# Moving the phase of the next block pair against the expert steps, and the place of the conv output, in a fused hybrid-mixer and PEER kernel

**Profiler page.** One profiled execution on the slowest core, in us unless ns is written; L12 is line 12 of the kernel. 1 busy time (PEld: TensorE's weight loads), 2 busy tenths in 40 slices (PEclk: granted clock), 3 DMA queues, 4 the chain that ended last, 5 costly groups with the idle time before them and its releaser, 6 DMA issues.

```text
span 3531.7 us, 31894 instructions
## 1 busy us (share of the span) xinstructions
PE 2850.3 (81%) x10300; PEld 1818.3 (51%) x10300; DVE 2698.1 (76%) x5568; ACT 965.6 (27%) x1920; POOL 1212.0 (34%) x1039
## 2 busy tenths in 40 slices
PE   8859887897878888698887988789786988866666
PEld 7647555464546646365454645457354664632222
DVE  2267878977798877978779787987779787697665
ACT  1112332224312242223322243123422234211111
POOL 0012343333433333333433334333333233334442
PEclk9779999898989999899898999889898999988888
DMA  3229999999999989999999999998999998989997
GB/s 146 119 77 375 386 414 395 374 400 363 396 384 391 364 344 380 365 390 378 421 403 367 398 392 408 385 371 344 359 399 374 375 378 312 404 329 397 421 421 322
DMA packets 181317, 1273.40 MB, mean 361 GB/s; under 512 B 21152, under 2 KB 21408, under 8 KB 30624
## 3 DMA queue, kind: packets, MB, share of 16 engines
q0 software_dynamic: 147456, 1073.81, 76.1%
q1 hardware_dynamic: 31392, 189.16, 13.2%
q10 hardware_dynamic: 2304, 8.39, 0.6%
HBM read 1262.89 MB, written 8.39 MB: 360 GB/s over the span
## 4 chain that ended last, share of the span: by engine, by line
PE 53%; DVE 23%; DMA 9%; issue 8%; ACT 6%; POOL 0%; ACTq 0%; DVEq 0%; POOLq 0%
PE acc L1195 22%; PE pD L971 9%; DVE ring L688 7%; DMA ring<-in_peer,idx 7%; PE pA L1160 5%; PE pA L1137 5%; PE pC L971 3%; DVE XB L663 2%; DMA wst<-in_w_all 2%; ACT L708 2%; DVE ar L436 1%; PE pD L978 1%; DVE ar L555 1%; PE pC L1118 1%; PE pA L1089 1%
## 5 line engine op out<-in xcount | busy, mean ns | idle before, releaser
L394 POOL DMA_INDIRECT ring<-in_peer,idx x1024 | 1209.6, 1181 | 2287.6 <-PE acc L1195 1889.4
L1195 PE MATMUL acc<-ring,diag 128*128 128x512 f32 x2540 | 1327.3, 673 | 423.1 <-ACT diag L931 395.3
L688 DVE CUSTOM_DVE_ANT_0 ring<-ring,H 128x1024 f32<-128x1024 f32 x1024 | 1232.2, 1223 | 212.5 <-DMA ring<-in_peer,idx 203.1
L1195 PEld LDWEIGHTS acc<-ring,diag 128*128 128x128 f32 x2540 | 532.1, 217 | 1079.7 <-issue 577.9
L663 DVE SCALAR_TENSOR_TENSOR XB<-ring,wgt,XB 128x1024 f32<-128x1024 f32 x389 | 499.9, 1285 | 23.4 <-DVE wgt L653 0.3
L920 ACT ACTIVATE gel<-dots 128x4 f32<-128x4 f32 x256 | 52.5, 205 | 1164.7 <-DVE dots L688 1163.9
L971 PE MATMUL pD<-hTx,wst 128*128 128x256 f32 x1344 | 318.0, 393 | 35.6 <-issue 24.7
L708 ACT ACT_TABLE_LOAD x261 | 334.9, 1283 | 7.9 <-POOL maskn L382 3.2
L931 ACT ACTIVATE diag<-ident,wgt 128x128 f32<-128x128 f32 x635 | 212.6, 392 | 389.3 <-DVE wgt L653 389.2
L971 PEld LDWEIGHTS pD<-hTx,wst 128*128 128x128 f32 x1344 | 261.2, 197 | 91.3 <-issue 41.8
L1160 PE MATMUL pA<-hTx,wst 128*128 128x256 f32 x896 | 206.6, 389 | 8.9 <-ACT hTx L876 8.9
(11 more groups left out here) (186 smaller groups left out, 2716.7 us busy)
## 6 DMA issues: line engine op xcount, KB each, us to landing
wst<-in_w_all SPq DMA_DIRECT2D x133, 1024.0 KB, 9.6
ring<-in_w_all SPq DMA_DIRECT2D x19, 1024.0 KB, 14.9
ring<-in_peer,idx POOLq DMA_INDIRECT x1024, 10.2
H<-in_norm SPq DMA_DIRECT2D x16, 512.0 KB, 13.9
ar<-in_x SPq DMA_DIRECT2D x8, 512.0 KB, 6.2
XB<-in_x SPq DMA_DIRECT2D x8, 512.0 KB, 8.7
stream<-XB ACTq DMA_DIRECT2D x8, 512.0 KB, 9.2
ar<-stream SPq DMA_DIRECT2D x8, 512.0 KB, 7.9
```

Of the source, the lines that this page charges most:

```text
L394: pool.indirect_dma_start(ring[:, s % RING, :], None, peer[:, :], bass.IndirectOffsetOnAxis(idx[:, n % 4, k:k + 1], 0)).then_inc(s_land[s ...
L688: dve.tensor_tensor_reduce(u, u, H[:, n % 3, :], 1.0, 0.0, ALU.mult, ALU.add, dots[:, k:k + 1]).then_inc(s_dot, 1)
L1195: mm = pe.matmul(acc[:, j * 512:(j + 1) * 512], diag[:, r % RD, :], ring[:, s % RING, D + j * 512:D + (j + 1) * 512], start=(k == 0), stop ...
```

**Old kernel.**

- median of 3 runs: 3540.4 us (3533.49 to 3547.81)
- the profiled execution: 3533.49 us, span 3531.7 us
- PE busy: 2850.3 us, 81%
- DVE busy: 2698.1 us, 76%
- ACT busy: 965.6 us, 27%
- POOL busy: 1212.0 us, 34%
- DMA: 1273.40 MB, mean 361 GB/s
- chain that ended last: PE 53%, DVE 23%, DMA 9%, issue 8%, ACT 6%

**Reference program.**

```python
def reference(x, norm1_w, w_in, ..., peer_w_q, peer_sub_keys, peer_u, peer_v, final_norm_w):
    for i in range(DEPTH):
        h = rmsnorm(x, norm1_w[i])
        x = x + hybrid_mixer(h, w_in[i], ssm_conv_w[i], ..., w_out[i])
        h = rmsnorm(x, norm2_w[i])
        x = x + peer_ffn(h, peer_w_q[i], peer_sub_keys[i], peer_u[i], peer_v[i])
    return rmsnorm(x, final_norm_w)

def hybrid_mixer(h, w_in, ...):
    proj = jnp.einsum('bsd,de->bse', h, w_in)
    q, k, v, z, xbc, dt_raw, sc_b, sc_c, sc_v = jnp.split(proj, cuts, axis=-1)
    y_sb = stick_breaking_attention(q, k, v)
    xbc = jax.nn.silu(causal_depthwise_conv(xbc, ssm_conv_w) + ssm_conv_b)
    y_ssm = rmsnorm((ssd_scan(xs, dt, A, Bm, Cm) + ssm_D * xs) * jax.nn.silu(z), ssm_norm_w)
    y_sc = sc_b * causal_depthwise_conv(sc_c * sc_v, sc_conv_w)
    return jnp.einsum('bse,ed->bsd', jnp.concatenate([y_sb, y_ssm, y_sc], -1), w_out)

def peer_ffn(h, w_q, sub_keys, u, v):
    q = jnp.einsum('bsd,de->bse', h, w_q).reshape(b, s, PEER_HEADS, 2, half)
    s_top, i_top = lax.top_k(jnp.einsum('bshtk,tnk->bshtn', q, sub_keys), PEER_TOPK)
    cand = s_top[..., 0, :, None] + s_top[..., 1, None, :]
    best, pos = lax.top_k(cand.reshape(b, s, PEER_HEADS, kk), PEER_TOPK)
    expert = jnp.take_along_axis(cand_idx.reshape(b, s, PEER_HEADS, kk), pos, axis=-1)
    gate = jax.nn.softmax(best, axis=-1)
    act = jax.nn.gelu(jnp.einsum('btd,bthkd->bthk', h, u[expert]))
    return jnp.einsum('bthk,bthkd->btd', gate * act, v[expert])
```

**Change tried.** It shifts nearly all yielded times: the start of a group's preparation (`F_X`, `F_N`, `F_E1`) and all its later pieces stand 0.05 to 0.13 of a stage later against the expert steps, and the top-k of the first item starts at 0.895 instead of 0.823. The rule for which rows VectorE adds has fewer cases. The output of the convolution lies in the group's two `XB` slots, whose former contents must have been stored, instead of `ar` 0 and 1. The load of the next group's x waits for the first item's `idx` instead of for the first top-k stage. The scratch of the first item's candidate top-k is `AR[4]` instead of `AR[3]`. ScalarE waits for the transposed first block before it normalises the second. Context lines are cut here.

```diff
@@ -67,11 +67,8 @@
     n, k = divmod(s, SLOTS)
-    step = s % (2 * SLOTS)
-    if n >= ITEMS - 2 or step >= 100:
+    if n >= ITEMS - 2 or k >= SLOTS - 16 and n == last(GROUP_OF[n]):
         return k % 4 == 3
-    if 16 <= step < 40 or 68 <= step < 100:
-        return k % 4 >= 2
     return k % 8 in (3, 6, 7)
@@ -102,8 +99,8 @@
     spans = [0.5 + w / 1024 for _, _, w in head_widths(g)]
-    unit = 0.21 / sum(spans)
-    out, at = [], 0.355
+    unit = 0.22 / sum(spans)
+    out, at = [], 0.425
     for span in spans:
@@ -111,17 +108,18 @@
 def ssm_times(g):
-    return [(0.166 + 0.097 * i, 0.087) for i in range(len(GROUPS[g]))]
-
-
-F_X, F_N = -0.14, -0.065
-F_E1, D_E1 = -0.015, 0.0265
-F_E2, D_E2 = 0.17, 0.038
-F_WO, D_WO = 0.575, 0.022
-F_N2 = 0.67
-F_H2T = 0.70
-F_WQ, D_WQ = 0.718, 0.024
-F_ST2, D_BLK = 0.823, 0.112
+    unit = 0.19 / len(GROUPS[g])
+    return [(0.225 + i * unit, unit) for i in range(len(GROUPS[g]))]
+
+
+F_X, F_N = -0.01, 0.0
+F_E1, D_E1 = 0.035, 0.0265
+F_E2, D_E2 = 0.23, 0.04
+F_WO, D_WO = 0.66, 0.018
+F_N2 = 0.738
+F_H2T = 0.772
+F_WQ, D_WQ = 0.79, 0.024
+F_ST2, D_BLK = 0.895, 0.115
@@ -186,7 +184,9 @@
             T = P * len(GROUPS[g])
-            return ar[:, 0:2, :].rearrange("p a c -> p (a c)")[:, 0:6 * T].rearrange("p (c t) -> p c t", c=6)
+            lo = GROUPS[g][0] % 4
+            slots = XB[:, lo:lo + len(GROUPS[g]), :].rearrange("p a c -> p (a c)")
+            return slots[:, 0:6 * T].rearrange("p (c t) -> p c t", c=6)
@@ -309,7 +309,7 @@
                 if g > 0:
-                    sp.wait_ge(s_st1, g)
+                    sp.wait_ge(s_idx, GROUPS[g - 1][0] + 1)
                 for i, n in enumerate(GROUPS[g]):
@@ -328,7 +328,7 @@
             def norm2_rows(g):
-                yield g - 1 + 0.60
+                yield g - 1 + 0.62
                 sp.wait_ge(s_ys, last(g) + 1)
@@ -412,7 +412,7 @@
                     for r in range(2):
-                        yield base + F_N + 0.016 * i + 0.030 + 0.004 * r
+                        yield base + F_N + 0.012 * i + 0.008 + 0.003 * r
                         dve.wait_ge(s_hTp, 2 * n + r + 1)
@@ -427,6 +427,9 @@
                 xbcT = conv_out(g)
+                for n in seqs:
+                    if n >= 4:
+                        dve.wait_ge(s_stored[n % 4], 16 * (n // 4))
                 for i in range(6):
@@ -438,18 +441,18 @@
-                yield base + F_E1 + D_E1 * 5.6
+                yield base + F_E1 + D_E1 * 5.3
                 dve.wait_ge(s_evA, 10 * g + 6)
                 tt(d8(0), d8(0), bias, ALU.add).then_inc(s_sp, 1)
-                yield base + F_E1 + D_E1 * 6.4
+                yield base + F_E1 + D_E1 * 6.3
                 dve.wait_ge(s_a, 2 * g + 1)
-                yield base + F_E1 + D_E1 * 6.7
+                yield base + F_E1 + D_E1 * 7.0
                 dve.wait_ge(s_evA, 10 * g + 7)
@@ -516,7 +519,7 @@
-                    yield at + 0.72 * u
+                    yield at + 0.65 * u
                     y = y_ssm
@@ -536,11 +539,11 @@
                     then(tt(y, y, tmp, ALU.add))
-                    yield at + 0.85 * u
+                    yield at + 0.78 * u
                     dve.wait_ge(s_ydg, 2 * n + 2)
                     tt(y, y, gates(g)[:, i, :], ALU.mult).then_inc(s_ys, 1)
-                    yield at + 1.06 * u
+                    yield at + 0.98 * u
                     dve.wait_ge(s_ynT, n + 1)
@@ -549,7 +552,7 @@
                     hb = NH_SB * n + h
-                    yield base + f + 0.65 * d
+                    yield base + f + 0.45 * d
                     tb, sb_ = AR[h % 2], AR[2 + h % 2]
@@ -560,7 +563,7 @@
                 for c in range(4):
-                    yield base + F_WO + D_WO * c + 0.024
+                    yield base + F_WO + D_WO * c + 0.014
                     dve.wait_ge(s_o, 4 * g + c + 1)
@@ -576,18 +579,18 @@
                 for c in range(4):
-                    yield base + F_WQ + D_WQ * c + 0.035
+                    yield base + F_WQ + D_WQ * c + 0.027
                     dve.wait_ge(s_sc, 4 * g + c + 1)
                     wk = [(AR[4], AR[0])[i][:, j * P:(j + 1) * P] for i, j in halves]
-                    yield from top16(base + F_WQ + D_WQ * c + 0.035, D_WQ / 4, src, wk,
+                    yield from top16(base + F_WQ + D_WQ * c + 0.027, D_WQ / 4, src, wk,
                                      [t8[:, i, j, :] for i, j in halves], [ti[:, i, j, :] for i, j in halves])
                     at = base + F_ST2 + D_BLK * i
-                    cand, work = (AR[2], AR[1])[i], (AR[3], AR[0])[i]
+                    cand, work = (AR[2], AR[1])[i], (AR[4], AR[0])[i]
                     yield at
@@ -728,12 +731,12 @@
                     xs = AR[4 + i]
-                    yield base + F_N + 0.016 * i
+                    yield base + F_N + 0.012 * i
                     tables(LOG)
                         chunk_used(act, ("w3", g - 1))
-                    if n > 0 and i == 0:
+                    if n > 0:
                         act.wait_ge(s_hTr, 2 * n)
@@ -749,8 +752,6 @@
                     act.wait_ge(s_pj, 12 * g + c + 1)
-                    if c == 0 and g > 0:
-                        act.wait_ge(s_idx, GROUPS[g - 1][0] + 1)
                     evict("x", pre[:, 2 * c:2 * c + 2, 3:3 + T], two((pD, pC)[c % 2]))
@@ -780,7 +781,7 @@
                 evict("sc", prod[:, :, 2:2 + T], pv)
-                yield base + F_E1 + D_E1 * 6.1
+                yield base + F_E1 + D_E1 * 5.95
                 tables(LOG)
@@ -816,7 +817,7 @@
                     act.activation(AR[2], AR[2], ACT.Exp).then_inc(s_L, 1)
-                    yield at + 0.91 * u
+                    yield at + 0.84 * u
                     tables(LOG)
@@ -827,7 +828,7 @@
                         hb = NH_SB * n + h
-                        yield base + f + 0.25 * d
+                        yield base + f + 0.15 * d
                         tables(SIG)
@@ -843,7 +844,7 @@
                         hb = NH_SB * n + h
-                        yield base + f + 1.25 * d
+                        yield base + f + 1.0 * d
                         act.wait_ge(s_wTp, hb + 1)
@@ -852,7 +853,7 @@
                             i = seqs.index(n)
-                            yield base + f + 1.65 * d
+                            yield base + f + 1.35 * d
                             act.wait_ge(s_pv, hb + 1)
@@ -876,12 +877,12 @@
                 for c in range(4):
-                    yield base + F_WQ + D_WQ * c + 0.020
+                    yield base + F_WQ + D_WQ * c + 0.014
                     act.wait_ge(s_q2, 4 * g + c + 1)
                                    ACT.Copy).then_inc(s_q2T, 1)
-                    yield base + F_WQ + D_WQ * c + 0.031
+                    yield base + F_WQ + D_WQ * c + 0.023
                     act.wait_ge(s_kp, 4 * g + c + 1)
@@ -953,7 +954,7 @@
                     for r in range(2):
-                        yield base + F_N + 0.016 * i + 0.022 + 0.004 * r
+                        yield base + F_N + 0.012 * i + 0.006 + 0.003 * r
                         pe.wait_ge(s_xn, n + 1)
@@ -1068,7 +1069,7 @@
                     mm.then_inc(s_ydg, 1)
-                    yield at + 1.0 * u
+                    yield at + 0.95 * u
                     pe.wait_ge(s_yn, n + 1)
@@ -1096,7 +1097,7 @@
                         hb = NH_SB * n + h
-                        yield base + f + 1.05 * d
+                        yield base + f + 0.85 * d
                         pe.wait_ge(s_w, hb + 1)
@@ -1106,7 +1107,7 @@
                         mm.then_inc(s_wTp, 1)
-                        yield base + f + 1.4 * d
+                        yield base + f + 1.15 * d
                         c, lo, b = h // 2, HD * (h % 2), blk(n)
@@ -1131,7 +1132,7 @@
                         if i:
-                            yield base + F_WO + D_WO * c + 0.010
+                            yield base + F_WO + D_WO * c + 0.007
                         for k in range(KT):
@@ -1152,7 +1153,7 @@
                     for f in range(2):
-                        yield base + F_WQ + D_WQ * c + 0.010 * f
+                        yield base + F_WQ + D_WQ * c + 0.008 * f
                         if c >= 2 and f == 0:
@@ -1161,7 +1162,7 @@
                     mm.then_inc(s_q2, 1)
-                    yield base + F_WQ + D_WQ * c + 0.025
+                    yield base + F_WQ + D_WQ * c + 0.018
                     pe.wait_ge(s_q2T, 4 * g + c + 1)
```

**Forecast.** It took VectorE (around the top-k) and TensorE (in the projections) to bound the kernel in turn, not the gathers. Sum: 3540 + 70 + 24 - 35 + 5 = about 3604 us; predicted 3600 us, range 3510 to 3700.

**Effect.** New time over old: 1.039, so slower.

The kernel after takes 3682.32 us (median of 4 runs, 3672.66 to 3688.22) against 3544.11 us before on the same chip: a ratio of 1.039 (95% interval 1.0353 to 1.0426), some 138 us slower. The prediction was 3600 us, 3510 to 3700.

What follows compares the result with a forecast made beforehand.

Steps and rivals of the forecast that it cites:

- Late start at the boundary: At the seven group boundaries: first gathers some 5 steps late and x load waiting on the same indices; 10 us each, 70 in all.
- a chain of x, norm and transposes: At group boundaries: x load (7.9 us), then ScalarE's norm and transposes at steps 129 to 131; part of the 10 us each.
- The split: Row additions: 35 more rows on TensorE, 94 us of its time, a quarter showing, about 24 us; VectorE relieved of 45 us.
- The overlap credit: Second item's top-k overlaps TensorE-bound projections more: 0.03 of a 410 us stage at half use, 5 us per group, -35 us.
- The wait for a store ahead of the convolution: In the last two groups, the convolution waits for a store: some 5 us.
- The strongest way to the other side: Boundary loss caught up from refilled ring, full stretches overlapping 10 us more per group: about 3475 us; faster given chance 0.18.
- the bubble: At each group boundary: the time lost while VectorE has only two dots and the gate, estimated at 10 us.
- the full stretches: VectorE full around the top-k (48.99 of 50 us), TensorE full in the projections (48.26 of 50 us).

**Why the prediction was wrong.**

The direction was right (slower), and the size was not: +60 us forecast, +138 us measured, more than double. The time of 3682 us lies in the stated range, near its upper end.

**Main cause.** The change lets the indices of a group's first item be finished about 2 steps ahead of their use instead of 11, and puts the x load behind them. So at each of seven boundaries the DMA engines first run dry (share 0.08 over 9 us where it was 0.99), and at six of them they then get gathers, x and weights at once. With the gathers alone held back that long in the kernel before, it took 45 us more (ratio 1.0128). With x and the weight chunks behind it loaded early in the kernel after, 32 us came back (ratio 1.0301 instead of 1.039). Together these are about 77 us of the 138. Moving the whole phase and nothing else cost 74 us, and 56 us once the split of the rows moved along.

**Late start at the boundary: right in size, wrong in a detail.** The prediction took 10 us a boundary, 70 us in all, for late gathers and a late x load; the two runs give 45 + 32 = 77 us. It expected VectorE to stand and wait, and with the gathers alone held back it did: its waits for gathered rows rose from 203.1 to 259.2 us, and the first eight steps of a group took 27.2 us instead of 19.3. What it had wrong is the way of the x load. It expected a chain of x, norm and transposes. But TensorE's wait for the normalised x hardly changed when x was loaded early (120.7 to 110.9 us). The x load cost by what it crowded: two weight chunks stood behind it in SyncE's stream, and the 3 MB, released by the same indices as the gathers, made those land in 15.1 us instead of 10.2. From a group's first gather to its first dot product it took 10.9 us instead of 6.4 at the boundary to group 3, and 31 us more over all boundaries. The Trainium skill, DMA: Bandwidth & Descriptors, section "Anatomy of one DMA — SWDGE (gpsimd) path", says that a wait on a semaphore happens on the sequencer that issues the DMA, and that the DMA engines only work off their queues. The trace agrees: GpSimd stood 11.48 us at the wait for the indices while the DMA engines ran dry.

**The split: right in sum, by a price that was too high.** The prediction priced a row added by TensorE at four records of 673 ns, 94 us for 35 rows, and let a quarter show, 24 us. Alone the new split cost 23 us. But the additions took 68.6 us more in the trace (1327.3 to 1395.9 us), 1.96 us a row, since matmul records overlap: the price is the group's busy time over its rows, 1327.3 / 635 = 2.09 us, not the sum of the means. About a third showed, not a quarter, so the sum came out right by luck.

**The overlap credit: the step that failed.** The prediction gave back 35 us for the second item's top-k overlapping the projections more. The overlap itself came: at the boundary to group 3 it grew from 14.5 to 33.7 us, with TensorE busy for 31.17 and VectorE for 33.17 of 33.80 us. But no time came back with it. The time was lost ahead of it: in the 15.05 us behind the group's first dot product TensorE is busy for 9.44 and VectorE for 10.66, where TensorE was busy throughout before; over the kernel TensorE's idle time rose by 63.7 us and VectorE's by 190.8 us, and a stage became 20 us longer. The runs agree. With x loaded early the kernel after still costs 106 us. The phase with its split moved along cost 56 of these, and it brings the top-k and the projections hardly nearer to each other (an overlap of 17.5 us). The new split cost 23 as measured alone. The 27 us left, as far as these terms add up, are what the new spacing of the pieces costs, with the conv output's new place and its store wait, where a gain of 35 was forecast. The credit was drawn from yielded times, which only give an order; how far two pieces overlap, and what it is worth, is set by the waits between and ahead of them.

The sum forecast 64 us, 74 short of the 138. The credit that did not come (35), the 11 us of the phase that the late gathers do not explain and the 27 us of the new spacing make up 73 of these. The boundary adds 7, and the split and the store wait, which is within the 27, take 6 off. The credit's own working was off too: 0.03 of 410 us at half use is 6 us a group and 43 in all, not 35.

**The wait for a store ahead of the convolution: present, its cost not measured.** It was taken at 5 us. The trace after shows two such waits of VectorE, 11.3 us in all, in stretches where TensorE is busy for the whole 10 us ahead of their end. No run leaves them out.

**The strongest way to the other side** was that the ring is refilled and the bubble made up, while the full stretches overlap by 10 us more in each group. The overlap grew by 19 us at the boundary looked at. The bubble was not made up: in the 20 us behind the held-back first dot product the DMA engines moved 422 GB/s where they had moved 377 before, which leaves little to catch up with. By the prediction's own terms this way gives 3604 - 70 - 70 = 3464 us, not 3475.

The runs are put together as 45 (late gathers) + 11 (rest of the phase) + 23 (split) + 32 (x and chunks) + 27 (rest) = 138 us. The last term is what the others leave, so that it comes to 138 proves nothing. It takes the terms as additive, which they are only roughly: the split cost 23 us in the old schedule, but giving the old split back to the kernel after changed nothing that its interval can tell (1.0378 against 1.039). That the late gathers cost 45 us in the shifted kernels too is not shown either: VectorE's wait for rows rose by 56.1 us with the gathers alone held back, but only by 10.6 us (to 213.7) with the phase and its split moved, and by 12.8 us (to 215.9) in the kernel after with x early. There VectorE has the second item's top-k to do at that place, and other waits rise. What makes the last 27 us is open. One candidate, argued and not run alone, is the wait for the normalised x, which rose from 26.6 to 120.7 us: ScalarE holds the second block's norm until VectorE has taken the first block's transposes (a wait of 7.1 us for it at one boundary), and TensorE's transposes now stand right behind ScalarE's norm in time. Others are VectorE's waits in the heads (101.4 to 125.5 us with x early) and for the output projection (99.3 to 152.3 us).

**What to carry to other kernels.**

In a software pipeline, what must be early is the thing that lets the next transfers start; compare its distance from first use with the time that a row takes from issue to landing, with what shares the queues at that moment, and look whether the DMA engines run dry ahead of it. If they are nearly full behind it as well, price the dry time itself, and look for the consumer's wait over all the steps in which the ring refills, not at the first one alone. Before counting a gain from two pieces that will overlap more, look at what stands ahead of them: the overlap can come and the time still be lost there. Before moving a load behind a new wait, look at what stands behind it in the same issuing stream: it moves too, and all of it starts at the same moment as whatever else was waiting.

**What the runs showed of the hardware.**

The same TensorE work takes longer once the feed has holes. With the phase alone moved, or the gathers alone held back, TensorE runs the same 10300 matmuls, but its busy time is 2908.9 and 2885.4 us instead of 2850.3, and the mean granted clock of the execution 0.890 and 0.895 instead of 0.906. The two busy lines of the pages, phase alone first:

```profile
PE 2908.9 (81%) x10300; PEld 1852.2 (51%) x10300; DVE 2698.2 (75%) x5568; ACT 981.0 (27%) x1929; POOL 1200.6 (33%) x1039
```

```profile
PE 2885.4 (80%) x10300; PEld 1841.2 (51%) x10300; DVE 2701.1 (75%) x5568; ACT 966.1 (27%) x1920; POOL 1201.7 (33%) x1039
```

At the boundary of the kernel after the granted clock is 0.66 over 20 us, with TensorE busy for 8.07 of them, and 1.00 before, with TensorE busy throughout; 0.66 is a mean of the two levels, 1.2 and 2.4 GHz. The Trainium skill, TensorE: Matmul & The Clock Gate, section "Part 1: The HAM clock gate (the "warmup" mystery)", has the gate throttled by default and released by activity; by that rule a starved stretch would cost once as idle time and once more by a slower clock, and the trace agrees in direction. How much of the 45 and 74 us is the clock was not measured apart.
